# A two-group decoder block on eight cores: x and y laid out tile by tile, norm sums at other places, 17 of 22 down products ahead of the last gate

## Chip, cores and metric

One Trainium2 chip, all 8 cores of it, each running the same program on its own 2,048 tokens; nothing is exchanged between cores. The metric is the device time in microseconds (us) of the slowest core, and the median over runs. "TensorE" (PE in the profile) does the matrix products, "VectorE" is DVE, "ScalarE" is ACT, GpSimd is POOL and SyncE is SP. The last two only issue transfers here.

## What is computed

The reference is a decoder block of width 1024 over 2 x 8192 tokens. Cut to what matters:

```python
h = rmsnorm(x, g_pre_mix) * (1 + sc1) + sh1
proj = h @ w_in                       # u_pool, u_x, u_b, u_c, z_a, z_b: 6 x 1024 columns
y_a = grouped(multiscale_pool(u_pool) @ w_pool) * pool_scale
y_b = (u_b * causal_dwconv(u_c * u_x, conv_w, conv_b)) @ w_bout
merged = sigmoid(z_a) * y_a + sigmoid(z_b) * y_b
x = x + gt1 * rmsnorm(merged @ w_o, g_post_mix)
h = rmsnorm(x, g_pre_ffn) * (1 + sc2) + sh2
up = causal_dwconv(h @ w_up, ffn_conv_w, ffn_conv_b)      # 2 x 2816 columns
ff = (gelu(gate) * val) @ w_down
x = x + gt2 * rmsnorm(ff, g_post_ffn)
```

sh1, sc1, gt1, sh2, sc2, gt2 are `c @ w_ada + b_ada`. The four rmsnorms are called 1 to 4 below, in this order.

## The kernel before

**Tiling.** A core works its 2,048 tokens off as two groups (`g` = 0, 1) of 1,024 tokens plus a 17-token halo. A group has three token tiles (`n` = 0, 1, 2) of about 342 columns. Features lie on the 128 partitions, in 8 chunks `c` of 128; the hidden width 2,816 is 22 chunks `f`. A product of one output chunk and one token tile is 8 matmuls (22 in down), and its result takes one PSUM bank of 8.

**Banks.** `take` (L310) gives out the banks round robin: the product at place i of TensorE's program uses the bank of the product at place i-8 and waits until that one's reader has freed it. So the place of a product in the program decides whose reader it waits for.

**Norm sums.** `ones(which, g, n)` (L339) sums 1,024 squares per token with 8 matmuls against a matrix of ones; it waits for the squares of ScalarE (`SQA`) and of VectorE (`SQD`). `rs` on ScalarE (L519) makes the reciprocal root out of it (Ln, then Exp). For norms 1 and 3 VectorE multiplies by it (`prenorm_x`, L813) and ScalarE scales and shifts (`prenorm_h`, L528); for norms 2 and 4 VectorE does two operations per chunk (`postnorm`, L894), of which the second adds into X.

**Stages of a group.** Mixing (pool, convolution, gates), then a stage in which `ZB` (gate b), `bo` (w_bout) and `wo` (w_o) run tile by tile with norm 2 and norm 3 between them (L444 to L467), then up with a convolution and gelu, and then down. Every engine has one fixed order of instructions, written out by hand, and waits on semaphores.

**Down** (L492 to L515). The hidden products of chunk f are ready when VectorE has written `GBUF` chunk f (L1064). TensorE first adds up FS = 14 of the 22 products of eight (c, n) pairs ("early", in all 8 banks), waits for chunk 21, adds the other 8, then goes on: norm sum `ones(1, 1, 0)` of the next group's tile 0, down (2,2), chunk 3 for all tiles, and then chunks 4 to 7 tile by tile, with the next group's `ones(1, 1, n)` and this group's `ones(4, g, n)` between them. The results are copied out by ScalarE where c+n is even and by VectorE where it is odd (`evac4`).

**x of the next group.** SP streams it tile by tile into a buffer `XST` of one tile (L1132). Its space is free only when the last gate is done, so tile 0 is issued after chunk 21 of `GBUF`; tile n is issued when `prenorm_x` has read tile n-1. ScalarE takes seven of the eight squares of a tile and VectorE one (`squares1` L540, `square1` L786). Weights go through a ring of 13 slots, loaded by POOL in the order of use (L1109), each as soon as the slot's last product is done. `xT` is [group, 1024, 1041] in memory, so a tile's row on one partition is 8 pieces of 342 or 357 floats, and one load has 1,024 pieces; `yT` likewise.

**The end.** In group 1 the last tile's output is stored chunk by chunk (L1159), after `postnorm4(1, 2)`.

## Time and profile before

| what | us |
|---|---|
| median of 3 runs | 1078.05 |
| lowest and highest run | 1077.59, 1115.68 |
| profiled execution, its own time | 1075.32 |
| its span, core 2 (slowest) | 1073.7 |
| span of the fastest core (4) | 1065.2 |

The profile is that of core 2. Its span is what lies between its first and last instruction; 1.6 us of the execution lie around it. A row of the timeline gives the start in us from the span's start, the length, the engine, the line of the code, and in brackets how long the engine was idle before and what ended that. The mean granted TensorE clock was 0.984 to 0.987 on all cores.

### The profile page before, as it was taken

What the parts mean: (1) busy time and instruction counts of PE and PEld (TensorE: products, weight loads), DVE (VectorE), ACT (ScalarE), POOL (GpSimd) and SP (SyncE); (2) the same over time, 40 slices, a digit from 0 to 9 for tenths busy, and PEclk for the clock granted to TensorE, in tenths of its full rate; (3) what the DMA queues carried; (4) which work ended last, traced back from release to release, by engine and by line L of the source; (5) the groups of instructions that cost most, each with busy time, mean ns of one, the idle gap of its engine ahead of it and who ended that gap; (6) DMA issues with size and microseconds to landing.
All of it is one profiled execution on the core that took longest, in us unless ns stands there. A gap on an engine that the chain in (4) does not pass through costs nothing.

```text
span 1073.7 us, 19598 instructions; the slowest of 8 cores (1065.2 to 1073.7 us)
## 1 busy us (share of the span) xinstructions
PE 977.4 (91%) x6912; PEld 646.6 (60%) x6912; DVE 669.9 (62%) x977; ACT 525.0 (49%) x960; POOL 91.1 (8%) x175
## 2 busy tenths in 40 slices
PE   1389989999889999998779999999988999999995
PEld 1156656666556666665446666666655666666663
DVE  1367844535555898994265786453655589899136
ACT  1353312124666887874245332223457688786122
POOL 4000111000100111001001001000010000000000
PEclk9999999999999999999898999999999999999998
DMA  9994099940480954427569808641157183331205
GB/s 168 217 171 83 11 160 172 174 76 14 77 147 8 150 94 76 67 41 138 108 141 200 224 22 134 126 77 19 20 85 133 16 143 61 55 56 28 42 1 157
DMA packets 38127, 104.44 MB, mean 97 GB/s; under 512 B 3312, under 2 KB 15776, under 8 KB 38032
## 3 DMA queue, kind: packets, MB, share of 16 engines
q0 software_dynamic: 25008, 86.06, 47.7%
q1 hardware_dynamic: 13024, 17.12, 5.5%
q8 instruction: 58, 0.95, 0.3%
q14 instruction: 37, 0.30, 0.1%
HBM read 176.57 MB, written 8.39 MB: 172 GB/s over the span
## 4 chain that ended last, share of the span: by engine, by line
PE 77%; DMA 6%; DVE 6%; issue 6%; ACT 4%; POOL 0%; DVEq 0%; ACTq 0%; SPq 0%; POOLq 0%
PE ps L327 68%; PE ps L394 9%; DMA ring<-w_ada 3%; DMA aS<-xT 2%; DMA ring<-w_in 2%; DVE aS L900 1%; DVE aT L820 1%; DVE aS L951 1%; PE ps L335 1%; DVE aG L1064 1%; DVE aS L955 1%; ACT aT L523 0%; ACT aH L612 0%; ACT aH L619 0%; ACT aH L536 0%
## 5 line engine op out<-in xcount | busy, mean ns | idle before, releaser
L327 PE MATMUL ps<-aH,ring 128*128 128x342 bf16 (+1 forms) x4416 | 658.1, 309 | 5.9 <-DMA ring<-w_in 5.9
L327 PEld LDWEIGHTS ps<-aH,ring 128*128 128x128 bf16 x4416 | 427.7, 97 | 222.7 <-issue 7.2
L394 PE MATMUL ps<-aG,ring 128*128 128x342 bf16 (+1 forms) x1056 | 159.4, 313 | 6.9 <-DVE aG L1064 6.9
L394 PEld LDWEIGHTS ps<-aG,ring 128*128 128x128 bf16 x1056 | 104.6, 99 | 60.7 <-issue 7.5
L327 PE MATMUL ps<-aG,ring 128*128 128x342 bf16 x768 | 119.3, 307 | 2.5 <-ACT aS L569 2.5
L327 PEld LDWEIGHTS ps<-aG,ring 128*128 128x128 bf16 x768 | 74.1, 97 | 40.3 <-issue 3.2
L581 ACT ACTIVATE aS<-ps 128x342 f32<-128x342 f32 x156 | 62.8, 453 | 31.9 <-PE ps L327 28.6
L327 PE MATMUL ps<-aH,ones 128*128 128x342 bf16 (+1 forms) x144 | 29.6, 358 | 50.5 <-ACT aH L547 21.9
L900 DVE TENSOR_TENSOR aS<-aS,aT 128x342 f32<-128x342 f32 (+1 forms) x96 | 48.1, 508 | 23.7 <-ACT aT L526 23.7
L536 ACT ACTIVATE aH<-aT,mod,der 128x342 bf16<-128x342 f32 (+1 forms) x72 | 43.3, 665 | 33.9 <-DVE ctf L971 19.7
L1002 DVE TENSOR_TENSOR aS<-ps,aS 128x342 f32<-128x342 f32 (+1 forms) x48 | 24.7, 515 | 55.7 <-PE ps L327 55.7
L581 ACT ACTIVATE aG<-ps 128x342 f32<-128x342 f32 x108 | 44.7, 454 | 28.7 <-PE ps L327 28.2
L852 DVE TENSOR_TENSOR aG<-aG 128x1040 f32<-128x1040 f32 (+3 forms) x40 | 49.5, 1237 | 13.6 <-ACT aG L552 11.1
L569 ACT ACTIVATE aS<-ps 128x342 f32<-128x342 f32 x48 | 21.2, 457 | 74.4 <-PE ps L327 74.4
L677 ACT ACTIVATE aS<-ps 128x342 f32<-128x342 f32 (+1 forms) x48 | 21.9, 456 | 66.2 <-PE ps L327 66.2
L904 DVE SCALAR_TENSOR_TENSOR aX<-aS,der,aX 128x342 f32<-128x342 f32 (+1 forms) x96 | 53.6, 569 | 0.0
L820 DVE TENSOR_TENSOR aT<-aX,aT 128x342 f32<-128x342 f32 (+1 forms) x72 | 33.9, 513 | 30.2 <-ACT aT L526 24.1
L327 PEld LDWEIGHTS ps<-aH,ones 128*128 128x128 bf16 x144 | 14.7, 108 | 62.7 <-issue 54.3
L889 DVE TENSOR_TENSOR aS<-ps,aS 128x342 f32<-128x342 f32 x48 | 24.6, 513 | 42.5 <-PE ps L327 38.4
L1109 POOL DMA_DIRECT2D ring<-w_in x48 | 25.9, 548 | 281.6 <-PE ps L327 124.1
L682 ACT ACTIVATE aS<-aS,prm_s 128x1026 f32<-128x1026 f32 x16 | 19.9, 1243 | 60.4 <-DVE aS L1002 60.4
L1109 POOL DMA_DIRECT2D ring<-w_up x44 | 23.3, 529 | 284.1 <-PE ps L327 278.1
(80 smaller groups left out, 909.1 us busy)
## 6 DMA issues: line engine op xcount, KB each, us to landing
ring<-w_in POOLq DMA_DIRECT2D x48, 512.0 KB, 17.2
ring<-w_up POOLq DMA_DIRECT2D x44, 512.0 KB, 8.5
ring<-w_ada POOLq DMA_DIRECT2D x24, 512.0 KB, 23.4
ring<-w_down POOLq DMA_DIRECT2D x32, 352.0 KB, 4.4
yT<-aX SPq DMA_DIRECT2D x3, 1368.0 KB, 11.2
ring<-w_bout POOLq DMA_DIRECT2D x8, 512.0 KB, 14.2
ring<-w_o POOLq DMA_DIRECT2D x8, 512.0 KB, 8.2
aX<-xT POOLq DMA_DIRECT2D x2, 1368.0 KB, 37.1
```

Source lines behind the costliest of these rows:

```text
L327: m = e.matmul(ps[:, 0:cols], l, r, start=i == 0, stop=i == len(pairs) - 1)
L394: m = e.matmul(ps[:, 0:wide(n, XO)], wd(g, c, f), gb(f, n), start=f == 0, stop=f == NFF - 1)
L536: a = e.activation(hv(c, n, first), TT[c % 3][:, 0:wide(n, first)], AF.Identity, bias=mod(shcol + c), scale=der(acol + c))
L581: e.activation(part(RR[s][v], n, XM), bank("up", g, f, v, n)[:, 0:wide(n, XM)], AF.Copy).then_inc(*RE.on("up", g, f, v, n))
L677: e.activation(part(UX[c % 2], n, XV), bank("ux", g, c, n)[:, 0:wide(n, XV)], AF.Copy).then_inc(*UXE.on("ux", g, c, n))
L820: e.tensor_tensor(TT[c % 3][:, 0:w], x, rst[:, 0:w], ALU.mult).then_inc(*XN.on(which, g, n, c))
L852: e.tensor_tensor(dst[:, lo:NT], src[:, lo:NT], src[:, lo - sh:NT - sh], ALU.add).then_inc(*PL.on(g, c, st))
L889: e.tensor_tensor(TMPB[i % 2][:, 0:w], bank("bo", g, n, c)[:, 0:w], SIGB[i % 4][:, 0:w], ALU.mult).then_inc(*BM.on("bo", g, n, c))
L900: e.tensor_tensor(ov(c), ov(c), rst[:, 0:w], ALU.mult).then_inc(*ON.on(which, g, n, c))
L904: e.scalar_tensor_tensor(x, ov(c - 1), der(scol + c - 1), x, ALU.mult, ALU.add).then_inc(*XR.on(which, g, n, c - 1))
L1002: e.tensor_tensor(part(VV[s], n, XV), bank("uc", g, c, n)[:, 0:wide(n, XV)], part(UX[s], n, XV), ALU.mult).then_inc(*VE.on("uc", g, c, n))
L1109: e.dma_start(out=RING[s][:, 0:cols], in_=dr[wname][b]).then_inc(*WL[s].on(tag, by=16))
```

## The change

- `xT` is [group, 128, 8 x 1041] and `yT` [group, 128, 8 x 1024] in memory, tile after tile, and within a tile chunk after chunk. A partition's row of a tile is one piece of 10.9 or 11.4 KB; one load has 128 of them. The host packs and unpacks.
- FS goes from 14 to 17.
- In the stage of w_bout and w_o, `ones(3, g, 0)` moves from behind the `wo` products of tile 1 to behind the first `bo` and `ZB` of tile 2; `ones(2, g, n-1)` moves from c = 0 to c = 1; up(g, 2, 0) moves ahead of `ones(2, g, 2)`, and ScalarE's `r_evac(g, 2, 0)` ahead of `rs(2, g, 2)`.
- In down, `ones(1, 1, 1)` moves from behind c = 6 to behind c = 7 of tile 0; `ones(1, 1, 2)` from behind c = 5 to behind c = 6 of tile 2; `ones(4, g, 1)` from c = 4 to c = 5 of tile 2 (`ones(4, g, 0)` stays at c = 4 of tile 1).
- All eight squares of the next group's tiles are ScalarE's. Its squares of tile 1 come behind c = 6 instead of c = 4, and `rs(1)` and `prenorm` of tile 1 behind the squares of `ones(4, g, 0)`, on both engines.
- VectorE's `postnorm4(g, 1)` comes in two parts: chunks 0 to 3 behind the copy of (5, 2), the rest behind the squares of tile 2.

```diff
-FS = 14
+FS = 17
...
-                e.wait_ge(*SQD.at(which, g, n))
+                if which != 1 or g == 0:
+                    e.wait_ge(*SQD.at(which, g, n))
...
-                        if n >= 1 and c == 0:
+                        if n == 2 and c == 0:
+                            ones(3, g, 0)
+                        if n >= 1 and c == 1:
                             ones(2, g, n - 1)
...
-                    if n == 1:
-                        ones(3, g, 0)
...
                 up(g, 1, 0)
+                up(g, 2, 0)
                 ones(2, g, 2)
-                for f in range(2, FP):
+                for f in range(3, FP):
...
                         down(g, c, n)
-                        if n >= 1 and c == 4:
+                        if n == 0 and c == 7 and g + 1 < NG:
+                            ones(1, g + 1, 1)
+                        if n >= 1 and c == 3 + n:
                             ones(4, g, n - 1)
-                        if n == 0 and c == 6 and g + 1 < NG:
-                            ones(1, g + 1, 1)
-                        if n == 2 and c == 5 and g + 1 < NG:
+                        if n == 2 and c == 6 and g + 1 < NG:
                             ones(1, g + 1, 2)
...
-                for c in range(NCH - 1 if g > 0 else 4):
+                for c in range(NCH if g > 0 else 4):
                     a = e.activation(hv(c, n, 0), xin(g, n, c), AF.Square)
...
                 r_evac(g, 1, 0)
+                r_evac(g, 2, 0)
                 rs(2, g, 2, RSB[0])
-                r_evac(g, 2, 0)
...
                         evac4(g, c, n)
-                        if more and n == 0 and c == 4:
+                        if more and n == 0 and c == 6:
                             squares1(g + 1, 1)
-                        if more and n == 0 and c == 6:
-                            rs(1, g + 1, 1, RSA[1])
-                            prenorm_h(1, g + 1, 1, 0, 0)
-                        if n >= 1 and c == 4:
+                        if more and n == 2 and c == 4:
+                            squares1(g + 1, 2)
+                        if n >= 1 and c == 3 + n:
                             rs(4, g, n - 1, RSB[(n - 1) % 2])
-                            if more and n == 2:
-                                squares1(g + 1, 2)
...
                     squares4(g, n)
+                    if more and n == 0:
+                        rs(1, g + 1, 1, RSA[1])
+                        prenorm_h(1, g + 1, 1, 0, 0)
...
-                        if n >= 1 and c == 4:
-                            postnorm4(g, n - 1)
-                            if more and n == 2:
-                                square1(g + 1, 2)
+                        if n == 1 and c == 4:
+                            postnorm4(g, 0)
+                        if n == 2 and c == 5:
+                            postnorm4(g, 1, 0, 4)
                     square4(g, n)
+                    if more and n == 0:
+                        for k in range(NCH):
+                            prenorm_x(1, g + 1, 1, k, RSA[1], 0, 0)
+                    if n == 2:
+                        postnorm4(g, 1, 4, NCH + 1)
...
-                dst = XST[:, 0:NCH * w].rearrange("p (c t) -> p c t", c=NCH)
-                e.dma_start(out=dst, in_=src).then_inc(*XSL.on(n, by=16))
+                lo, hi = NCH * TB[n], NCH * TB[n + 1]
+                e.dma_start(out=XST[:, 0:hi - lo], in_=xT[g][:, lo:hi]).then_inc(*XSL.on(n, by=16))
...
-                dst = yT[g].rearrange("(c p) t -> p c t", p=128)[:, :, lo - XO:hi - XO]
+                dst = yT[g][:, NCH * (lo - XO):NCH * (hi - XO)].rearrange("p (c t) -> p c t", c=NCH)
```

## Rows read from the trace of the kernel before

**Rows 1.** The page, part 1: busy us, share of the span, instructions.

```profile
PE 977.4 (91%) x6912; PEld 646.6 (60%) x6912; DVE 669.9 (62%) x977; ACT 525.0 (49%) x960; POOL 91.1 (8%) x175
```

**Rows 2.** Span and mean granted TensorE clock of each core.

```profile
core 2: 1073.7 us, clock 0.984
...
core 5: 1068.6 us, clock 0.984
```

**Rows 3.** The waits of TensorE: line, releaser, us in total, times, longest.

```profile
PE ps L327 <- ACT aH L547: 21.9, 2, 15.5
...
PE ps L335 <- DMA ring<-w_ada: 15.8, 6, 2.9
```

**Rows 4.** Timeline of TensorE, core 2, down of group 0: start us, us, instruction.

```profile
468.12 16.37 PE L394 MATMUL ps<-aG,ring 128*128 128x340 bf16 x112
487.74 10.87 PE L394 MATMUL ps<-aG,ring 128*128 128x340 bf16 x64 [3.25 <-DVE aG L1064]
498.50 1.38 PE L327 MATMUL ps<-aH,ones 128*128 128x357 bf16 x8
...
528.52 2.44 PE L327 MATMUL ps<-aH,ones 128*128 128x342 bf16 x8 [6.38 <-ACT aH L547]
...
539.76 1.32 PE L327 MATMUL ps<-aQ,ones 128*128 128x340 bf16 x8 [2.02 <-ACT aQ L635]
...
564.55 2.44 PE L327 MATMUL ps<-aH,ones 128*128 128x342 bf16 x8 [6.20 <-DVE aH L793]
...
574.36 2.60 PE L327 MATMUL ps<-aH,ring 128*128 128x357 bf16 x16
```

**Rows 5.** The same on core 5: the sum for tile 1, with no wait.

```profile
523.32 1.32 PE L327 MATMUL ps<-aH,ones 128*128 128x342 bf16 x8
```

**Rows 6.** Timeline of all engines, core 2, entry of down, group 0.

```profile
486.37 1.22 DVE L1064 TENSOR_TENSOR aG<-aS 128x1024 bf16<-128x1024 f32 x1
...
493.48 1.06 POOL L1109 DMA_DIRECT2D ring<-w_down  x2 [24.13 <-PE ps L394]
495.18 2.85 ACT L547 ACTIVATE aH<-aS 128x357 bf16<-128x357 f32 x7 [10.10 <-PE ps L394]
```

**Rows 7.** The streamed tiles of x (SP, L1136): issue to landing.

```profile
DMA to landing us min/median/max: 6.4/7.4/18.3
```

**Rows 8.** The page, part 3: queue, packets, MB, share of 16 engines.

```profile
q0 software_dynamic: 25008, 86.06, 47.7%
q1 hardware_dynamic: 13024, 17.12, 5.5%
```

**Rows 9.** Timeline of TensorE on core 2, stage of w_bout and w_o, group 0.

```profile
275.35 1.32 PE L327 MATMUL ps<-aH,ones 128*128 128x342 bf16 x8 [1.66 <-ACT aH L619]
...
288.41 1.32 PE L327 MATMUL ps<-aG,ring 128*128 128x342 bf16 x8 [1.27 <-ACT aS L569]
...
304.81 1.32 PE L327 MATMUL ps<-aH,ones 128*128 128x342 bf16 x8 [2.29 <-ACT aH L619]
...
313.75 1.32 PE L327 MATMUL ps<-aH,ones 128*128 128x342 bf16 x8 [0.64 <-DVE aH L917]
```

**Rows 10.** Timeline of ScalarE on core 2 in the same stage.

```profile
281.29 1.79 ACT L536 ACTIVATE aH<-aT,mod,der 128x342 bf16<-128x342 f32 x3
...
286.51 1.28 ACT L569 ACT_TABLE_LOAD   x1
```

**Rows 11.** Timeline of TensorE on core 2, entry of down, group 1.

```profile
995.12 39.72 PE L394 MATMUL ps<-aG,ring 128*128 128x340 bf16 x262 [3.60 <-DVE aG L1064]
```

**Rows 12.** Timeline of all engines on core 2, the end.

```profile
1060.18 0.93 DVE L935 TENSOR_TENSOR aQ<-aS 128x342 bf16<-128x342 f32 x2
...
1061.37 1.34 PE L327 MATMUL ps<-aQ,ones 128*128 128x342 bf16 x8 [1.72 <-DVE aQ L935]
...
1065.37 0.51 DVE L900 TENSOR_TENSOR aS<-aS,aT 128x342 f32<-128x342 f32 x1
...
1066.28 0.51 DVE L900 TENSOR_TENSOR aS<-aS,aT 128x342 f32<-128x342 f32 x1
```

More of the change, by code:

```diff
@@ L786, in square1 @@
             def square1(g, n):
-                if g == 0:
-                    e.wait_ge(*XF[n].at(g))
-                else:
-                    e.wait_ge(*XSL.at(n))
-                    e.wait_ge(*FULL.at("up", g - 1, NFF - 1, 1, NTILE - 1))
-                for c in range(NCH - 1 if g > 0 else 4, NCH):
+                e.wait_ge(*XF[n].at(g))
+                for c in range(4, NCH):
                     m = e.tensor_tensor(hv(c, n, 0), xin(g, n, c), xin(g, n, c), ALU.mult)
@@ L936, in square4, with postnorm4 @@
                 m.then_inc(*SQD.on(4, g, n))
-            def postnorm4(g, n):
-                if g == 0 and n == 0:
-                    e.wait_ge(*DERS.at(3))
-                for c in range(NCH):
-                    e.wait_ge(*of_dn(g, c, n).at("dn", g, c, n))
-                for c in range(NCH + 1):
+            def postnorm4(g, n, k0=0, k1=NCH + 1):
+                if k0 == 0:
+                    if g == 0 and n == 0:
+                        e.wait_ge(*DERS.at(3))
+                    for c in range(NCH):
+                        e.wait_ge(*of_dn(g, c, n).at("dn", g, c, n))
+                for c in range(k0, k1):
                     postnorm(4, g, n, c, lambda k: os4(k, n), RSB[n % 2], 24, XO)
@@ L1085, in _ @@
                         evac4(g, c, n)
-                        if more and n == 0 and c == 4:
-                            square1(g + 1, 1)
-                        if more and n == 0 and c == 6:
-                            for k in range(NCH):
-                                prenorm_x(1, g + 1, 1, k, RSA[1], 0, 0)
-                        if n >= 1 and c == 4:
-                            postnorm4(g, n - 1)
-                            if more and n == 2:
-                                square1(g + 1, 2)
-                    square4(g, n)
+                        if n == 1 and c == 4:
+                            postnorm4(g, 0)
+                        if n == 2 and c == 5:
+                            postnorm4(g, 1, 0, 4)
+                    square4(g, n)
+                    if more and n == 0:
[3 more added lines that the diff above has]
+                        postnorm4(g, 1, 4, NCH + 1)
                     if more and n == 2:
@@ L1161, in _ @@
                 e.wait_ge(*XR.at(4, 1, 2, c))
-                e.dma_start(out=yT[1][128 * c:128 * (c + 1), lo - XO:hi - XO],
+                first = NCH * (lo - XO) + c * (hi - lo)
+                e.dma_start(out=yT[1][:, first:first + hi - lo],
                             in_=xs(2, c, XO)).then_inc(*ST[2].on(*((1,) if c == NCH - 1 else (1, c)), by=16))
@@ L1222, in _host_inputs @@
             lo = max(start, 0)
-            xT[g][:, lo - start:] = x[b, lo:start + NT, :].T
+            cols = np.zeros((NCH, 128, NT), np.float32)
+            cols[:, :, lo - start:] = x[b, lo:start + NT, :].T.reshape(NCH, 128, -1)
+            for n in range(NTILE):
+                t = cols[:, :, TB[n]:TB[n + 1]].transpose(1, 0, 2)
+                xT[g][:, NCH * TB[n]:NCH * TB[n + 1]] = t.reshape(128, -1)
         for p in range(CW):
@@ L1248 @@
         for g in range(NG):
-            out[b, t0 + g * GT:t0 + (g + 1) * GT, :] = y[g].T
+            for n in range(NTILE):
+                lo, hi = max(TB[n], XO) - XO, TB[n + 1] - XO
+                t = y[g][:, NCH * lo:NCH * hi].reshape(128, NCH, hi - lo)
+                out[b, t0 + g * GT + lo:t0 + g * GT + hi, :] = t.transpose(2, 1, 0).reshape(hi - lo, D)
     return out
```

18 lines of the change are left out of this document (7 added, 11 removed).

## Prediction, made before the changed kernel ran

> **What bounds the kernel now.** I read the page first: TensorE is busy 91% of the span and no other engine passes 62% [rows 1]. So the time is TensorE's work plus its idle stretches and what its clock loses after them, and every step below asks one thing: when is TensorE ready for the next product, and when is that product released? The clocks of all cores next: 0.984 on cores 2 and 5 alike, so no core is throttled more than another, and the metric takes the slowest, core 2 at 1073.7 [rows 2]. The waits of TensorE show where the change can act: squares by ScalarE, and at the start the loads of w_ada [rows 3]. The timeline puts the waits in order of time. In down of group 0 there are four: 3.25, 6.38, 2.02 and 6.20 us [rows 4]. A long wait costs more than itself: the 8 matmuls behind 6.38 and 6.20 took 2.44 us each time against 1.32 elsewhere [rows 4], which is the 1.2 GHz level for the 2.4 GHz one. One matmul at full clock is 16.37/112 = 0.146 us. From the sum at 564.55 to the first product of group 1 at 574.36 lie 52 matmuls, 7.6 us at that rate; they took 9.8, so the wait of 6.20 cost 2.2 more. The wait of 3.25 cost 10.87 - 64 x 0.146 = 1.5 more [rows 4].
>
> **1. 17 of 22 at the entry.** Down starts at 468.12. 8 x 17 = 136 products take 19.8 us, to 488.0; the last chunk of GBUF ends at 486.37 + 1.22 = 487.6 [rows 4, 6]. So the wait for it and its slow clock go: -4.8 us. But the next instruction in TensorE's order is the norm sum of the next group's tile 0. TensorE is through the other 40 products at 468.1 + 176 x 0.146 = 493.8. The sum needs the squares; ScalarE began them at 495.18, when x had landed, 7.4 us after the issue [rows 6, 7]. Seven took 2.85 us, so eight take 3.3. The sum also needs the bank of down (0,0), which ScalarE copies only after the squares: 0.5 more. That is 499.0, where the sum ran at 498.50 before [rows 4]; VectorE, freed of its square, cannot help, since (0,0) is ScalarE's. The load moves in two ways. Its 1,024 pieces are 64 per DMA engine; the SP queue's 13,024 packets filled 5.5% of 16 x 1073.7 us, 0.073 us each, so 4.6 us [rows 8]. POOL's queue wrote 86.06 MB in 47.7% of the same, 10.5 bytes per ns and engine, and most of it reads twice what it writes, some 21 in; at that rate 91 KB per engine take 4.3 us, and I take at most 1 us off, with the shorter list of pieces in it. Against it, two ring loads went out at 493.48, when down (0,2) was done, behind the x load [rows 6]; now (0,2) is done at 488 + 15 x 0.146 = 490.2, in the middle of it. I take 0.8 us later in all, between 1 earlier and 3 later. The sum then runs at 499.8, after a wait of 6.0, with 2.2 of slow clock: an effective 502.0 against 498.5, +3.5 us net. The FS change does not save its 4.8; the bound only passes from the gate to the load of x.
>
> **2. Norm sum of tile 1.** 6.38 us of wait and at least 1.1 of slow clock, 1.6 taken [rows 4]. It hangs on the load of x, which took 18.3 us with ring loads beside it and 6.4 without [rows 7]; core 5 had no such wait [rows 5]. The sum moves one product group (22 x 0.146 = 3.2 us) back, and the load gets larger packets beside the ring's. What is left is ScalarE: copy of (6,0), then eight squares, 0.5 + 3.3 = 3.8 against 3.2 of cover, a wait of 0.6. Net -7.4 us on core 2, +0.6 on cores like 5.
>
> The Trainium skill (DMA: Bandwidth & Descriptors, Queues, rings and completion order) says that an engine takes turns between queue rows packet by packet, by which an x load of long rows gets more of each turn. The same page (Specifications) puts line rate at 512 bytes and more, by which rows of 1.4 KB gain nothing from being joined; that is the rival "layout gives nothing" below. The trace has 0.073 us for 1.3 KB, which is below what the other queue's packets reach.
>
> **3. Norm sum 4 of tile 0.** Its wait of 2.02 [rows 4]: ScalarE did rs and prenorm of tile 1 ahead of its squares. Now these come behind, and the squares (2.4 us) are done 2.4 us after ScalarE's squares of tile 1, under the 4.4 us of a sum and a product group. -2.0 us.
>
> **4. Norm sum of tile 2.** 6.20 + 2.2 [rows 4]. It waited for VectorE's square, behind all 7.4 us of postnorm4. Now ScalarE does all eight squares at c = 4, and two product groups, 7.6 us with the sum between them, cover 3.3. -8.4 us. The stall has a successor: prenorm_x of tile 2 is now behind VectorE's copy of (7,2) (0.5), two squares (0.9) and five chunks of postnorm (0.91 each, the step of [rows 12]: 4.2), and takes 4.7. ScalarE waits there in prenorm_h, and behind it stands the copy of group 1's first product. That copy would end 11.3 us after down ends; TensorE reaches the product that needs its bank, eight places on, at 8 x 1.17 = 9.4. +2.1 us.
>
> Sum for down of group 0 on core 2: +3.5 - 7.4 - 2.0 - 8.4 + 2.1 = -12.2 us.
>
> **5. The stage of w_bout and w_o, twice.** It seems to save the waits of 1.66 and 0.64 [rows 9]. But the norm sum 2 of tile 1 also moves. Before, TensorE idled from 273.7 to 275.35; the sum 2 began 3.5 us later, at 278.8, and freed a chain on ScalarE: rs, six prenorms from 281.29, a table load at 286.51, then the sigmoid that frees ZB c = 2; TensorE waited for it with the eleventh product, to 288.41 [rows 9, 10]. Now the order from 273.7 is bo, ZB, sum 3, bo, ZB, sum 2: sum 2 begins at 273.7 + 5 x 1.165 = 279.5, 0.7 later. The sigmoid frees the bank 0.7 later, and by place i-8 the bank is now wanted by ZB c = 5, the tenth product from the start, not by bo c = 4, the eleventh. TensorE arrives there at 273.7 + 9 x 1.165 = 284.2 and goes on at 289.1: a wait of 4.9 us in place of 1.66 + 1.27, one product earlier. bo c = 4 starts at 290.2, not 288.4: +1.8, and +2.0 of slow clock, as after every wait above 3 us in [rows 4] and the like. The next wait of 2.29 [rows 9] takes 1.0 of it back; it is set by TensorE's own fourth wo product and ScalarE's queue and shrinks no further than about 1.4. The 0.64 is covered by up(g, 2, 0), as ScalarE is in prenorm_h meanwhile. +1.8 + 2.0 - 1.0 - 0.6 = +2.1 us per group, +4.2 in all. The ends: -2.3 per group if the sigmoid is not late, +3.8 if nothing is taken back.
>
> **6. Entry of down, group 1.** 3.60 of wait and 39.72 - 262 x 0.146 = 1.5 of slow clock go, 0.2 stays since the 136 products end with the gate [rows 11]. No x load here. -4.9 us.
>
> **7. The end.** VectorE's squares end at 1061.1 as before [rows 12], but five chunks of postnorm4(1) stand in front of postnorm4(2): to 1065.3, where it began at 1064.0. +1.3. SP stores tile 1 then, ahead of the chunks of tile 2, and 2.8 MB leave in the last 10 us instead of half. I take +2.0, between 1.3 and 5.
>
> **8. The start.** TensorE waits for w_ada behind the first x load [rows 3]. The piece count falls there too, 1 us of 4.6 as in step 1 at most 2; but the sum of tile 2 hangs on ScalarE and VectorE. -1.0, between 0 and -3. Later x and y transfers have hundreds of us of cover.
>
> **Sum.** -12.2 + 4.2 - 4.9 + 2.0 - 1.0 = -11.9 us: core 2 ends at 1061.8. Core 5 lacks the 8.0 of step 2 but had slow clock in two other places, so it gains about 7 and ends at 1061.5; the slowest core is at 1062 in either case. The profiled execution was 1075.3 for a span of 1073.7, so 1063.4; the median of the runs is 2.7 above it, so 1078.05 - 11.9 = 1066 us.
>
> **Rivals.**
> *The moves of step 5 are free* (the sigmoid is not late): -4.6 in place of +4.2, so 1057. For it: the waits are there to be had; against it: the count of banks. 0.12.
> *That, and x lands in time for step 1* (wait gone, -4.8 in place of +3.5): 1049. Against it: 493.8 for TensorE and 495.2 for the landing before a single square. 0.08.
> *Layout gives nothing*: the load of tile 1 still takes 18.3, of which the move hides 3.2; 3 us of wait and 1.6 of clock come back, the start gives nothing: +5.6, 1072. Core 5 has it only in part. 0.15.
> *Slower than before*: the new layout slows each transfer. One us more for a tile costs four (step 1, the start, and two tiles at the end), so it decides when a tile takes over 4.6 + 11.9/4 = 7.6 us of transfer. At twice 4.6 it is +18.4, so 1084.6. For it: y rows are now 32,768 bytes apart, a round number, and eight cores read and write at once; against it: nothing in the trace. 0.05. The Trainium skill (DMA: Bandwidth & Descriptors, Latency and other measured facts) has copies at half rate for row pitches of 4 MiB; no run here shows a pitch that large.
>
> **Numbers.** Forecast 0.60, its own range 1061 to 1071 from the bounds of steps 1, 7 and 8. The range 1056 to 1075 takes in the free moves and the layout that gives nothing. 2% of 1078, about what a measurement of this kernel can tell from no change, is 21.6 us, so faster begins at 1056.5: the double rival and a share of the single one, 0.12. Slower by over 2% would need 1099.6: 0.01. Within: 0.87.
>
> **What would show it.** Right: no wait for L1064 in either group; one of 5 to 7 us in front of the norm sum of tile 0 for L547; under 1 us for tile 1; none of 6 us for tile 2; in each group a wait near 4.9 for L569 with slow matmuls behind it; about 2 us early in group 1; x tile 1 landing in under 13 us. Wrong: a sum of tile 0 without a wait, or no wait for L569. The number fails most likely by the x load of step 1 or by the clock in step 5.

## The result, and the profile after

The changed kernel took 1068.29 and 1068.82 us, the kernel before on the same chip 1077.8 (median of 5). The ratio is 0.9918, 95% interval 0.9894 to 0.9942: about 9 us less, inside 2%. (Three more runs of the changed kernel, 1094 to 1248 us, and one of the kernel before, 1116 us, had some cores at a lower clock; all ratios here leave such runs out.) The forecast was 1066 us, the range 1056 to 1075.

The page of the changed kernel, its part 1 and part 3. TensorE's busy time is what it was [rows 1]; x and y now go in fewer, longer packets [rows 8].

```profile
PE 978.3 (92%) x6912; PEld 648.1 (61%) x6912; DVE 669.6 (63%) x974; ACT 525.3 (49%) x963; POOL 90.1 (8%) x175
...
q0 software_dynamic: 24336, 86.06, 47.5%
q1 hardware_dynamic: 4960, 17.12, 5.1%
```

The cores of the changed kernel. The slowest is now core 0; core 2, which set the time before [rows 2], is the fastest.

```profile
core 0: 1067.3 us, clock 0.979
...
core 2: 1058.2 us, clock 0.982
core 3: 1066.5 us, clock 0.979
...
core 5: 1059.3 us, clock 0.985
```

TensorE's waits on core 0: in total, times, longest. No wait for L1063 (L1064 before) is left; L571 (the sigmoid) and L628 (ScalarE's copy of down's results) are new as long waits.

```profile
PE ps L327 <- DVE aH L791: 13.9, 2, 7.8
PE ps L327 <- ACT aS L571: 9.5, 2, 4.8
PE ps L327 <- ACT aS L628: 7.5, 1, 7.5
...
PE ps L327 <- ACT aG L554: 1.4, 1, 1.4
```

One core misleads here, so I cut every core's TensorE timeline at the same instructions and took means over the eight: from 0 to the first `bo` product; to the last norm sum 3; (up, 137.8 us in every kernel); down to group 1's first product; to group 1's first `bo`; to its last norm sum 3; (up, 136.2); down of group 1 to the last norm sum; to the end.

| us | start | bo/wo 0 | down 0 | mixing 1 | bo/wo 1 | down 1 | end | mean span | slowest |
|---|---|---|---|---|---|---|---|---|---|
| before | 213.7 | 114.7 | 102.0 | 150.7 | 114.3 | 86.2 | 13.3 | 1068.7 | 1073.7 |
| after | 217.0 | 117.4 | 90.5 | 152.2 | 116.7 | 80.8 | 13.8 | 1062.4 | 1067.3 |
| difference | +3.3 | +2.7 | -11.5 | +1.5 | +2.4 | -5.4 | +0.5 | -6.3 | -6.4 |

So 16.9 us were gained in the two downs, and 10.4 given back at five other places.

Down of group 0 in the changed kernel, timeline of TensorE on core 0. These rows answer to [rows 4].

```profile
508.27 2.55 PE L327 MATMUL ps<-aH,ones 128*128 128x357 bf16 x8 [7.52 <-ACT aS L628]
510.61 26.92 PE L395 MATMUL ps<-aG,ring 128*128 128x342 bf16 x176
538.19 1.32 PE L327 MATMUL ps<-aH,ones 128*128 128x342 bf16 x8 [0.66 <-ACT aH L549]
...
542.54 1.32 PE L327 MATMUL ps<-aQ,ones 128*128 128x340 bf16 x8
...
564.01 1.33 PE L327 MATMUL ps<-aH,ones 128*128 128x342 bf16 x8
```

The gate wait is gone and the sum of tile 0 waits instead: 7.52 us here, 3.45 to 7.52 on the eight cores. What it waits for last is ScalarE's copy (L628), which stands behind the squares. Tile 1 waits 0.66, tile 2 and norm 4 not at all.

The same place on all engines, core 0. x is issued at 494.67, two ring loads 3.0 us behind it; ScalarE has waited for x until 504.56.

```profile
494.67 0.33 SPq L1131 DMA_DIRECT2D aS<-xT  x1
...
497.68 1.06 POOL L1106 DMA_DIRECT2D ring<-w_down  x2 [21.32 <-PE ps L395]
...
504.56 3.23 ACT L549 ACTIVATE aH<-aS 128x357 bf16<-128x357 f32 x8 [12.48 <-DMA aS<-xT]
507.69 1.46 ACT L628 ACTIVATE aS<-ps 128x340 f32<-128x340 f32 x4
```

Core 1 has the same distance of 3.0 us between the two issues, and its x is there 4.0 us sooner (5.72 us after its issue, 9.75 on core 0):

```profile
490.77 0.33 SPq L1131 DMA_DIRECT2D aS<-xT  x1
...
493.77 1.06 POOL L1106 DMA_DIRECT2D ring<-w_down  x2 [21.32 <-PE ps L395]
...
496.63 3.23 ACT L549 ACTIVATE aH<-aS 128x357 bf16<-128x357 f32 x8 [8.46 <-DMA aS<-xT]
```

The cores go in pairs here: of 0 and 1, 2 and 3, 4 and 5, 6 and 7, one has x after 5.67 to 5.90 us and the other after 7.92 to 9.75, and the slow one is the one that issues its x later, counted from its own first instruction (1.6 to 6.0 us later here, mostly from its start). In the kernel before it is the same (6.25 to 6.39 against 7.25 to 7.66, the slow ones being 0, 2, 5 and 7), and in the profiles of the eleven kernels below in all pairs but one, of which both cores had x after 5.8. Which core of a pair is the slow one changes from profile to profile. Why two neighbours differ, no run shows.

The stage of w_bout and w_o on core 0, where [rows 9] stood: one wait of 4.76 us with half the clock behind it in place of 1.66 and 1.27. The waits of 2.29 and 1.29 are those of the kernel before, unchanged.

```profile
291.98 2.44 PE L327 MATMUL ps<-aH,ring 128*128 128x342 bf16 x8 [4.76 <-ACT aS L571]
...
310.94 1.53 PE L327 MATMUL ps<-aH,ones 128*128 128x342 bf16 x8 [2.29 <-ACT aH L621]
...
337.34 1.32 PE L327 MATMUL ps<-aH,ones 128*128 128x342 bf16 x8 [1.29 <-ACT aH L621]
```

And the start, which no step of mine had lengthened. First the kernel before, core 0: timeline of TensorE, then the windows 55 to 62 and 135 to 160 us (busy time and count of each engine, granted clock, DMA share, GB/s).

```profile
50.77 4.93 PE L327 MATMUL ps<-aH,ring 128*128 128x357 bf16 x16 [2.77 <-DMA ring<-w_in]
56.81 1.32 PE L327 MATMUL ps<-aH,ones 128*128 128x342 bf16 x8 [1.11 <-DVE aH L793]
...
55.00:62.00 7.00, 5.89 (x39) 3.56 (x38) 3.90 (x10) 3.45 (x7) 0.00 (x0) 1.00 1.04 167
135.00:160.00 25.00, 20.45 (x166) 13.90 (x167) 10.39 (x17) 5.22 (x8) 2.67 (x5) 1.00 1.03 164
```

The changed kernel, the same rows.

```profile
48.76 2.74 PE L327 MATMUL ps<-aH,ring 128*128 128x357 bf16 x16
57.61 2.44 PE L327 MATMUL ps<-aH,ones 128*128 128x342 bf16 x8 [6.10 <-DVE aH L791]
...
55.00:62.00 7.00, 4.39 (x16) 2.38 (x17) 2.80 (x8) 2.34 (x6) 0.00 (x0) 0.57 1.05 170
135.00:160.00 25.00, 21.84 (x156) 13.57 (x155) 9.45 (x16) 4.19 (x6) 3.76 (x8) 0.86 1.04 161
```

The first two products no longer wait for w_in. They are done earlier, but the norm sum of tile 2 hangs on VectorE's squares and cannot start earlier. One wait of 6.10 stands where two of 2.77 and 1.11 stood, and the clock is at the 1.2 GHz level behind it. Over the eight cores the wait in front of this sum grew from 1.34 to 5.13 us, the sum from 1.46 to 2.44, and the granted clock from 55 to 62 us fell from 0.97 to 0.58, from 135 to 160 us from 0.98 to 0.93. The idle time between this sum and the first `bo` stayed (2.8 us in both): all that the stretch lost, 3.0 us, is clock.

The loss from 135 to 160 us stands behind a wait for w_in. Core 0, first before, then changed:

```profile
143.58 10.65 PE L327 MATMUL ps<-aH,ring 128*128 128x344 bf16 x72 [3.46 <-DMA ring<-w_in]
...
145.62 13.51 PE L327 MATMUL ps<-aH,ring 128*128 128x344 bf16 x72 [2.65 <-DMA ring<-w_in]
```

A wait of 1.8 us or more for w_in stands there on four cores before (two of them lost clock) and on seven in the changed kernel (five lost it). Other kernels with the same start lost clock there on one core (sigmoid early) to seven (layout alone), so this part goes by the execution as well.

### The profile page after: what moved, and what is told of

It reads as the page before. It is cut to its first block, busy times and chain, and to the rows that moved or that the text cites. A ratio compares the mean times of both kernels' runs of the same rounds, so it can differ in the third digit from the quotient of the medians.

```text
span 1067.3 us, 19589 instructions; the slowest of 8 cores (1058.2 to 1067.3 us)
## 1 busy us (share of the span) xinstructions
PE 978.3 (92%) x6912; PEld 648.1 (61%) x6912; DVE 669.6 (63%) x974; ACT 525.3 (49%) x963; POOL 90.1 (8%) x175
## 4 chain that ended last, share of the span: by engine, by line
PE 85%; DMA 5%; DVE 3%; issue 3%; ACT 2%; POOL 0%; DVEq 0%; ACTq 0%; SPq 0%; POOLq 0%
PE ps L327 73%; PE ps L395 12%; DMA ring<-w_ada 3%; DMA ring<-w_in 1%; DMA aS<-xT 1%; DVE aS L898 1%; PE ps L335 1%; ACT aH L549 1%; DVE aT L818 1%; ACT aH L538 0%; DVE aH L791 0%; POOL ring L1106 0%; ACT aH L621 0%; DVE aG L1063 0%; ACT L571 0%
## 5 line engine op out<-in xcount | busy, mean ns | idle before, releaser
L395 PE MATMUL ps<-aG,ring 128*128 128x342 bf16 (+1 forms) x1056 | 155.6, 309 | 0.0
L327 PE MATMUL ps<-aG,ring 128*128 128x342 bf16 x768 | 121.6, 312 | 0.0
L850 DVE TENSOR_TENSOR aG<-aG 128x1040 f32<-128x1040 f32 (+3 forms) x40 | 49.5, 1238 | 13.9 <-ACT aG L554 11.4
L571 ACT ACTIVATE aS<-ps 128x342 f32<-128x342 f32 x48 | 21.3, 456 | 75.1 <-PE ps L327 75.1
L898 DVE TENSOR_TENSOR aS<-aS,aT 128x342 f32<-128x342 f32 (+1 forms) x96 | 48.2, 510 | 14.2 <-ACT aT L528 14.2
L926 DVE COPY aS<-ps 128x342 f32<-128x342 f32 (+1 forms) x24 | 12.3, 514 | 66.2 <-PE ps L395 66.2
## 6 DMA issues: line engine op xcount, KB each, us to landing
yT<-aX SPq DMA_DIRECT2D x3, 1368.0 KB, 12.7
ring<-w_bout POOLq DMA_DIRECT2D x8, 512.0 KB, 12.6
```

Of the source, the lines that this page charges most:

```text
L327: m = e.matmul(ps[:, 0:cols], l, r, start=i == 0, stop=i == len(pairs) - 1)
L395: m = e.matmul(ps[:, 0:wide(n, XO)], wd(g, c, f), gb(f, n), start=f == 0, stop=f == NFF - 1)
L850: e.tensor_tensor(dst[:, lo:NT], src[:, lo:NT], src[:, lo - sh:NT - sh], ALU.add).then_inc(*PL.on(g, c, st))
L898: e.tensor_tensor(ov(c), ov(c), rst[:, 0:w], ALU.mult).then_inc(*ON.on(which, g, n, c))
```

## The experiments

Each is an edit of the kernel before or of the changed one. All the stage means, worked out as above; a row is one execution, the mean over its eight cores:

| us | start | bo/wo 0 | down 0 | mixing 1 | bo/wo 1 | down 1 | end | mean span | slowest |
|---|---|---|---|---|---|---|---|---|---|
| layout alone | 217.3 | 114.8 | 100.2 | 150.7 | 114.4 | 86.6 | 12.8 | 1070.8 | 1074.7 |
| all but layout | 215.4 | 117.4 | 91.7 | 152.2 | 117.2 | 80.8 | 14.2 | 1062.9 | 1068.8 |
| bo/wo sums back | 216.5 | 114.0 | 90.3 | 152.2 | 113.5 | 80.8 | 14.0 | 1055.3 | 1061.0 |
| sigmoid early | 216.0 | 112.8 | 90.7 | 152.2 | 112.0 | 80.8 | 13.7 | 1052.2 | 1057.8 |
| FS = 14 | 217.4 | 117.4 | 87.8 | 152.2 | 117.3 | 85.9 | 15.9 | 1068.0 | 1071.8 |
| tile 0's sum late | 217.2 | 117.3 | 87.2 | 152.2 | 117.5 | 80.8 | 15.9 | 1062.0 | 1066.4 |
| start's sum late | 216.1 | 117.2 | 90.1 | 152.2 | 117.1 | 80.8 | 14.2 | 1061.6 | 1066.6 |
| norm 4 back | 218.2 | 117.2 | 90.2 | 150.7 | 117.0 | 80.8 | 12.6 | 1060.5 | 1066.6 |
| four edits | 215.7 | 112.6 | 85.7 | 150.7 | 112.6 | 80.8 | 12.5 | 1044.6 | 1050.1 |
| and tile 1's sum | 215.2 | 112.6 | 85.9 | 150.7 | 112.1 | 80.8 | 12.5 | 1043.7 | 1047.5 |
| and norm 4's sum | 216.4 | 112.4 | 83.2 | 152.2 | 112.1 | 80.8 | 12.9 | 1044.0 | 1045.6 |

How far to trust a column: seven kernels have the same code and layout up to the first `bo` (after, layout alone, sums back, sigmoid early, FS = 14, tile 0's sum late, norm 4 back), and their starts are 216.0 to 218.2. So a difference of 1 us in the start says nothing by itself. Where the code is the same, down 0 repeats within 90.1 to 90.7, bo/wo 0 within 0.2, bo/wo 1 within 116.7 to 117.5, and the end only within 13.7 to 15.9. Six kernels rest on one time each: bo/wo sums back 1062.5 us, FS = 14 1073.3, tile 0's sum late 1068.0, start's sum late 1068.1, norm 4 back 1068.2 and the four edits 1051.6. Times of one kernel differ by 2 us and more (1046.0 to 1049.5 for the last one below), so with these the argument rests on the stages and the waits, not on the time.

### Layout alone, and all but the layout

The kernel before with the new layout of x and y, everything else as it was:

```diff
-    xT = dram("xT", [NG, D, NT])
+    xT = dram("xT", [NG, 128, NCH * NT])
```

> The kernel before with the new layout of x and y and nothing else. Theory (the layout helps where an x load runs beside ring loads and costs at the start): the wait for the squares of tile 1 in down of group 0, 4 to 6 us on three of eight cores before, is gone on all; the first weights of w_in land earlier, so TensorE does the first products sooner, idles 4 to 6 us instead of 1 to 3 before the norm sum of tile 2 at about 57 us, and that sum runs at the 1.2 GHz level on all cores (2.44 us for 8 matmuls) where it did so on one. From that sum to the first bo product: mean over the cores 158 to 160 against 156.8 before. Down of group 0 from its first product to the first product of group 1: mean 98 to 100 against 102.0. Ratio 0.997 to 1.001. Rival 1 (the layout gives nothing anywhere): all stages as before, ratio 1.000, waits of tile 1 on some cores as before. Rival 2 (the layout is most of the gain of the changed kernel): ratio 0.992 to 0.995.

The changed kernel with the old layout:

```diff
-    xT = dram("xT", [NG, 128, NCH * NT])
+    xT = dram("xT", [NG, D, NT])
```

> The changed kernel with the old layout of x and y. Theory: from the norm sum of tile 2 to the first bo product a mean of 157 us (159.8 in the changed kernel), the sum at about 57 us at full clock on most cores; in down of group 0 the load of tile 0 now runs beside the ring's w_down loads with short pieces, so its sum waits 1 to 4 us longer than the 3.5 to 7.5 of the changed kernel, and the load of tile 1 may miss its 3.2 us of cover on one or two cores. Both together cancel: ratio to the kernel before 0.990 to 0.994. Rival (the layout costs nothing at the start, its loss there is chance of the clock): 159 to 160 us in that stage here too, and a ratio of 0.995 or more since the help in down is lost.

Measured: 0.9982 (0.9965 to 0.9999) and 0.9942 (0.9927 to 0.9958) of the kernel before. The layout is worth 0.2% either way (0.9918 against 0.9942 in the changed kernel, with intervals that overlap). The stages show why so little: it takes 1.8 us off down 0 (102.0 to 100.2; in the changed kernel 1.2, 91.7 to 90.5) and gives that or more back at the start. With the old layout the starts are 213.7 and 215.4, with the new one 217.1 in the mean of the seven. The wait in front of the sum of tile 2 tells the layouts apart more clearly: 1.34 and 1.78 us in the mean with the old one, 4.1 to 5.1 with the new.

Both theories were too neat. With the layout alone the waits at tile 1 in down did not go: they fell from 2.0 to 0.9 us in the mean, 2.37 at most, on five cores. The early sum ran at the 1.2 GHz level throughout on five cores of eight, not on all, and the stretch from it to the first `bo` took 160.2 us. With the old layout in the changed kernel that stretch took 158.0, half way between theory (157) and rival (159 to 160), and the sum ran at full clock on three cores; the sum of tile 0 waited 1.3 us longer in the mean, 6.3 for 5.0.

What it does to the transfer: tile 0 of group 1 landed in 6.2 to 7.7 us before, 6.9 in the mean of the cores, and in 6.6 with the layout alone; with FS = 17, where ring loads come sooner, in 8.5 with the old layout and 7.2 with the new. The floor fell from 6.2 to 5.7, and core 2's worst tile from 18.3 [rows 7] to 14.3. The whole queue's share fell from 5.5% of 1073.7 us [rows 8] to 5.1% of 1067.3, that is 59.1 to 54.4 us per DMA engine, with bytes unchanged. The Trainium skill (DMA: Bandwidth & Descriptors, Specifications) puts line rate at 512 bytes and more: the trace agrees, with 8% between pieces of 1.4 and of 11 KB. Most of the help comes where ring loads run beside it: 1.3 us of 8.5 in the mean, 0.6 on the faster core of a pair and 2.0 on the slower. The same page (Queues, rings and completion order) says that an engine takes turns packet by packet; that this is the reason, no run here shows.

### The sums of the w_bout and w_o stage

The changed kernel with the norm sums of this stage at their old places; up(g, 2, 0) stays ahead of `ones(2, g, 2)`, and the wait of 0.64 stays away.

```diff
-                        if n == 2 and c == 0:
-                            ones(3, g, 0)
-                        if n >= 1 and c == 1:
+                        if n >= 1 and c == 0:
                             ones(2, g, n - 1)
...
+                    if n == 1:
+                        ones(3, g, 0)
```

> The changed kernel with the norm sums of the w_bout and w_o stage back in their places of before; up(g, 2, 0) stays ahead of the sum. Theory (the places cost 2.1 us per group by the bank that ZB c = 5 then waits for): the wait of 4.76 us for the sigmoid is gone, waits of 1.66, 1.27 and 2.29 are back, the sum behind up(g, 2, 0) waits for nothing; from the first bo product to the last norm sum 3 the mean is 114.0 in both groups against 117.4 and 116.6; the span of the slowest core is 5 us shorter than that of the changed kernel. Rival (free moves; the 4.76 is a wait that would fall elsewhere anyway): 116 to 117 stays.

Measured: 1062.53 us; the stages are 3.4 and 3.2 us shorter than in the changed kernel. The waits of 1.66 and 1.27 [rows 9] are back, with full clock behind them. Timeline of TensorE, core 0 of this kernel:

```profile
274.89 1.32 PE L327 MATMUL ps<-aH,ones 128*128 128x342 bf16 x8 [1.66 <-ACT aH L621]
...
287.95 1.32 PE L327 MATMUL ps<-aG,ring 128*128 128x342 bf16 x8 [1.28 <-ACT aS L571]
```

Next the other cure: leave the sums where the change put them, and let ScalarE free the bank sooner.

```diff
                     if n >= 1:
+                        sig_b(g, n, 2)
+                    if n == 2:
+                        rs(3, g, 0, RSA[0])
+                    if n >= 1:
-                        if n == 1:
-                            sig_b(g, n, 2)
                         rs(2, g, n - 1, RSB[(n - 1) % 2])
-                    for c in range(3 if n == 1 else 2, NCH):
+                    for c in range(3 if n >= 1 else 2, NCH):
```

> The changed kernel with ScalarE's sigmoid of ZB c = 2 of tile 2 ahead of rs(3, g, 0), as it already is for tile 1; TensorE's order is that of the changed kernel. Theory (the wait of 4.76 hangs on this one bank): it is gone, a wait of about 1 us for the sigmoid of c = 3 at bo c = 5 takes its place, without slow clock; from the first bo product to the last norm sum 3 a mean of 113 us in both groups against 117.4 and 116.6, and a ratio to the kernel before of 0.984 to 0.987. Rival (the chain norm sum, rs, six prenorms, table load bounds the stage whichever bank is asked for): a wait of 4 us or more stands at bo c = 5 instead, the stage stays at 116 to 117, ratio 0.991 to 0.993.

Measured: 0.9834 (0.9817 to 0.9852), stages 4.6 and 4.7 us shorter than in the changed kernel. Timeline of TensorE, core 0: the table load and the roots are still in ScalarE's queue, but the first bank that hangs on them is asked for one product later and is 1.27 us late in place of 4.76. The wait of 1.66 is gone too, as it was in the changed kernel. So with the sigmoid early the moved sums give what they were moved for: 112.8 and 112.0 us against 114.0 and 113.5 with the sums at their old places.

```profile
290.57 1.32 PE L327 MATMUL ps<-aG,ring 128*128 128x342 bf16 x8 [1.27 <-ACT aS L571]
...
297.97 4.81 PE L327 MATMUL ps<-aG,ring 128*128 128x342 bf16 x32 [0.26 <-DVE aG L890]
```

This settles the mechanism of step 5: it was not that a sum moved, but whose reader the bank at place i-8 belongs to.

### 17 or 14 products at the entry

```diff
-FS = 17
+FS = 14
```

> The changed kernel with FS = 14 again, nothing else. Theory (the entry of down is bound by whatever is last, gate or x load; the longer entry only passes the bound on in group 0): the gate wait returns, 3 to 3.6 us in both groups, with slow matmuls behind it; in group 0 the norm sum of tile 0 then waits 0 to 4 us in place of 3.45 to 7.52, since TensorE gets there 4 to 5 us later while x lands when it did; down of group 0 is 90 to 93 us against 90.5 in the mean over the cores, down of group 1 86 against 80.8. Rival (each group gains its 4.8 us from FS): down of group 0 is 95.3.

Measured: down 1 is 5.1 us longer, as expected. Down 0 is not longer but 2.7 us shorter, below the 90 to 93 of the theory and the 95.3 of the rival. Timeline of TensorE, core 2 of this kernel:

```profile
492.23 11.10 PE L395 MATMUL ps<-aG,ring 128*128 128x340 bf16 x64 [3.25 <-DVE aG L1063]
503.16 1.38 PE L327 MATMUL ps<-aH,ones 128*128 128x357 bf16 x8
```

Two short waits (3.25 us for the gate, then 0 to 1.28 for ScalarE) leave the sum at full clock, where FS = 17 has one long wait and slow products behind it: 2.2 of the 2.7 us. The other 0.5 us is the start of the sum, 30.2 us after down's first product in the mean against 30.6 with FS = 17. With FS = 14 the two ring loads leave 5.9 us after x on four cores (498.08 against 492.17 on core 2) and 4.2 on the others, with FS = 17 they leave 3.0 us after it; x lands in 6.2 us in the mean in place of 7.2. That gain is the slower core of each pair alone: 5.9 to 6.9 us in place of 7.9 to 9.75, where the faster one stays at 5.8 to 5.9 (5.7 to 5.9 with FS = 17). So the change of FS is worth +2.7 us in group 0 and -5.1 in group 1: a slower entry in one group, paid for by the other.

### The sum of tile 0 later

Two product groups more ahead of the sum, ScalarE's squares behind its copy of (2,0).

```diff
-                if g + 1 < NG:
-                    ones(1, g + 1, 0)
                 down(g, 2, 2)
                 for c in range(3, NCH - TAILC):
                     for n in range(NTILE):
                         down(g, c, n)
+                        if g + 1 < NG and (c, n) == (3, 0):
+                            ones(1, g + 1, 0)
```

> The changed kernel, but ScalarE squares the next group's tile 0 behind its copy of (2,0), and the norm sum of tile 0 comes behind down(3,0): 44 more products lie ahead of it, 6.4 us. Theory (the sum waits for the landing of x and then for the squares in ScalarE's queue): the wait in front of it falls from 3.45 to 7.52 us to 0 to 2 us (longest on cores 0 and 3, where x landed last), its half clock goes on most cores, and down of group 0 falls from 90.5 to 84 or 85 us in the mean. Rival (the bank is what holds it, or the delay is handed on to tile 1, whose load is issued only when tile 0 has been read): the wait stays at 3 us or more, or one of 4 to 6 us appears in front of the sum of tile 1, and down stays above 88 us.

Measured: down 0 is 87.2, 3.3 less than in the changed kernel, between the two theories. The wait at tile 0 is gone on seven cores (0.96 on core 3), but 1.4 to 4.65 us appeared at tile 1, which the rival had said. Core 4 of this kernel, TensorE and then ScalarE:

```profile
504.23 1.38 PE L327 MATMUL ps<-aH,ones 128*128 128x357 bf16 x8
...
529.33 2.44 PE L327 MATMUL ps<-aH,ones 128*128 128x342 bf16 x8 [4.65 <-ACT aH L549]
...
525.94 3.13 ACT L549 ACTIVATE aH<-aS 128x342 bf16<-128x342 f32 x8 [3.88 <-DMA aS<-xT]
```

The load of tile 1 is issued only when `prenorm_x` has read tile 0, so the distance from sum to sum is a chain of its own; taking 6.4 us of products out of it uncovers it.

### The start's sum later

```diff
-                    if n == 0:
-                        ones(*((4, g - 1) if g > 0 else (1, g)), NTILE - 1)
+                    if n == 0 and g > 0:
+                        ones(4, g - 1, NTILE - 1)
                     for c in range(2):
                         proj("ZA", g, c, n, XM)
+                    if n == 0 and g == 0:
+                        ones(1, g, NTILE - 1)
```

> The changed kernel, but in group 0 the norm sum of tile 2 comes behind the two ZA products of tile 0 instead of ahead of them. Theory (the start is longer than before because the first products run earlier and TensorE then idles 4 to 6 us in front of this sum and runs slowly behind it): the wait falls by 2.3 to about 2.6 us, the sum runs in 1.3 in place of 2.44 us on at least half of the cores, and the time to the first bo product (217.0 in the mean) falls by 3 to 4 us. Rival (the chain of tile 2 decides: squares, sum, root, prenorm, all of it behind VectorE): the first product of tile 2, four products behind the sum, then waits 1.5 us or more, and only 1 to 2 us are gained.

Measured: the wait fell from 5.13 to 2.27 us in the mean and the sum from 2.44 to 1.73, but 1.22 us of new waits appeared at the first product of tile 2 (0.49 to 2.04), and the start is only 0.9 us shorter: the rival, if with shorter waits than the 1.5 it named. Core 2 of this kernel, with the longest of them:

```profile
58.39 1.32 PE L327 MATMUL ps<-aH,ones 128*128 128x342 bf16 x8 [1.93 <-DVE aH L793]
...
66.41 8.87 PE L327 MATMUL ps<-aH,ring 128*128 128x342 bf16 x48 [2.04 <-DVE aH L825]
```

The kernels with this edit start at 215.2 to 216.4 (four of them), the seven without it at 216.0 to 218.2, so about 1.2 us is real, and no more: tile 2's chain of squares, sum, root and prenorm sets the pace there.

### Norm 4 of tile 1 back

```diff
-                        if n >= 1 and c == 3 + n:
+                        if n >= 1 and c == 4:
                             ones(4, g, n - 1)
...
-                        if n == 2 and c == 5:
-                            postnorm4(g, 1, 0, 4)
...
-                    if n == 2:
-                        postnorm4(g, 1, 4, NCH + 1)
```

> The changed kernel with the norm sum 4 of tile 1, its root and postnorm4 of tile 1 whole back at c = 4 of tile 2, the squares of the next group's tile 2 by ScalarE behind the root. Theory (the halves of postnorm4 behind the squares of tile 2 make prenorm_x late at the start of group 1 and add five chunks in front of the last postnorm4): the wait of 1.36 us early in group 1 goes, that stage falls from 152.2 to 150.7 us in the mean; from the last norm sum to the end it takes 1 us less than 13.8; and no wait of over 1 us appears in front of the sum of tile 2 in down. Rival (that sum needs the room that the split gave): a wait of 1 to 3 us in front of it, down of group 0 longer by as much, and no gain in the sum of the stages.

Measured: mixing 1 fell to 150.7, the end to 12.6, and down 0 stayed (90.2). The later sum, root and postnorm of tile 1 brought nothing and cost both; the gain at tile 2 came from its squares on ScalarE and the sum's place behind c = 6, both of which this kernel keeps. The end is 12.5 to 12.9 in the four kernels with this edit and 13.7 to 15.9 in the seven others that have the change's end.

### All that helped, together

The four edits (sigmoid early, tile 0's sum late, start's sum late, norm 4 back):

> Four edits to the changed kernel at once, each tried alone before: the sigmoid of ZB c = 2 of tile 2 ahead of the root of norm 3, the sum of tile 0 behind down(3,0), the sum of tile 2 at the start behind the ZA products, and norm 4 of tile 1 back at c = 4. Theory (they act at different places, so their gains add): mean stages in order 57.5, 158.9, 112.8, 137.8, 87.2, 150.7, 112.0, 136.2, 80.8, 12.6, a mean span of about 1047 us. Rival (a stall that one of them moves is met by another, above all tile 1's sum in down, which already waits 1.4 to 4.6 us with the sum of tile 0 moved): down of group 0 stays above 89 us or a stage is 2 us above its value alone.

Measured: a mean span of 1044.6, where the stages forecast add up to 1046.5; the gains add. Down 0 is at 85.7, with 1.7 to 3.4 us of wait at tile 1 on every core. The next kernel moves that sum too:

```diff
-                        if n == 0 and c == 7 and g + 1 < NG:
+                        if n == 1 and c == 4 and g + 1 < NG:
                             ones(1, g + 1, 1)
-                        if n >= 1 and c == 4:
+                        if (n, c) == ((1, 5) if g + 1 < NG else (1, 4)) or (n, c) == (2, 4):
                             ones(4, g, n - 1)
```

> The four edits, and the sum of the next group's tile 1 one product later, behind down(4,1) in place of down(7,0), this group's norm sum of tile 0 behind down(5,1). Theory (with the sum of tile 0 moved, the landing of x tile 1, squares behind it, is what the sum of tile 1 waits for, by 1.4 to 4.6 us; one more product is 3.2 us): the wait is 0 to 1.5 us, the sum runs in 1.3 us, down of group 0 is 84 us in the mean, the mean span about 1044, and the ratio to the kernel before 0.973 to 0.978. Rival (VectorE copies down(4,1) only behind prenorm_x of tile 1, which now comes 3.2 us later, and a bank is late): a wait of over 1 us with VectorE's copy as its end appears in tile 1 or 2 of down, and down stays at 86 us or more.

Measured: 0.9751 (0.9731 to 0.9772). Tile 1 waits 0.78 us on one core and not at all on seven now, but down 0 is 85.9: nothing gained. The rival's form with another waiter: postnorm4 of tile 0 on VectorE runs one product later, its squares of tile 1 stand behind, and norm sum 4 of tile 1 waits. Core 5, TensorE and VectorE:

```profile
524.49 1.33 PE L327 MATMUL ps<-aH,ones 128*128 128x342 bf16 x8
...
542.31 1.33 PE L327 MATMUL ps<-aQ,ones 128*128 128x342 bf16 x8 [2.57 <-DVE aQ L935]
...
541.13 0.93 DVE L935 TENSOR_TENSOR aQ<-aS 128x342 bf16<-128x342 f32 x2
```

So that sum moves one product as well, in group 0:

```diff
-                        if (n, c) == ((1, 5) if g + 1 < NG else (1, 4)) or (n, c) == (2, 4):
+                        if n >= 1 and c == (5 if g + 1 < NG else 4):
                             ones(4, g, n - 1)
```

> The kernel of the last run, but in group 0 norm sum 4 of tile 1, its root and postnorm4 of tile 1 come behind c = 5 of tile 2 instead of c = 4. Theory (with the sum of tile 1 moved, postnorm4 of tile 0 on VectorE runs 3.2 us later and the squares behind it are what norm sum 4 of tile 1 waits for, 2.6 to 3.0 us; one more product covers it, but the chain behind it starts no earlier): that wait goes, down of group 0 falls from 85.9 to about 83.3 us, the wait of 1.36 us at the start of group 1 comes back (150.7 to 152.2), so 1.2 us are gained, a mean span of about 1042.5. Rival (the stall is handed on in full, to the start of group 1): that stage grows by 2.5 us or more and nothing is gained.

Measured: 0.9731 (0.9700 to 0.9761). Down 0 fell to 83.2 and mixing 1 rose to 152.2, both as expected, 1.2 us net; the start was 1.2 us longer in this execution, so the mean span shows nothing of it, and the two ratios cannot be told apart. The stall is now at its next place, 0.6 to 1.6 us before norm sum 4 of tile 2, early in group 1, and tile 1's sum waits again on five cores, 0.33 to 2.14 us. Core 0 of this kernel:

```profile
551.94 1.34 PE L327 MATMUL ps<-aQ,ones 128*128 128x342 bf16 x8 [1.33 <-DVE aQ L935]
```

Both kernels are 27 to 29 us faster than the one before, 18 to 20 faster than the change.

## Why the prediction was right, and where it was not

| step | forecast, core 2 | measured, core 2 | measured, mean |
|---|---|---|---|
| 8, start | -1.0 | -3.0 | +3.3 |
| 5, bo/wo stages | +2.1, +2.1 | +4.2, +2.7 | +2.7, +2.4 |
| 1 to 4, down 0 | -14.3 | -16.5 | -11.5 |
| 4, early in group 1 | +2.1 | +1.5 | +1.5 |
| 6, down 1 | -4.9 | -5.4 | -5.4 |
| 7, end | +2.0 | +1.0 | +0.5 |
| sum | -11.9 | -15.5 | -6.3 |

The forecast of the time was 2 to 3 us low of 1068.3 to 1068.8. Much of that closeness is luck: the sum was made for core 2, which gained 15.5, while the mean over the cores gained 6.3 and the slowest core 6.4. The sum of step 5 also has a slip: its terms give +2.2 per group, not +2.1.

**Step 1** was right in its claim, that the bound passes from the gate to the load of x, and FS = 14 shows it. The wait of 6.0 was mis-sized both ways: 3.5 to 3.7 us on four cores, where x landed in 5.7 to 5.9 us and I had taken 8.2, and 5.7 to 7.5 on the four where it landed in 7.9 to 9.75. So the sign of 5 to 7 us held on three cores of eight, and its releaser is the copy (L628), not the squares: the 0.5 for the copy stood in the step and not in the sign. The slow clock behind it came on all.

**Step 2** was right: a wait of 0.65 for ScalarE's queue on all cores, forecast 0.6. It paid only on the three cores that had the wait before (3.98, 6.38, 5.40 us on cores 0, 2, 7), so the mean gained less than core 2. **Step 3** was right: 1.22 to 2.44 us of wait before, none after.

**Step 4**: the wait of 6.20 went, by the squares on ScalarE, and had its successor early in group 1, with 1.36 to 1.38 us of wait for 2.1: the arrangement right, the size a little off. Norm 4 back shows that the later norm 4 of tile 1 (sum, root and the two parts of postnorm4) was its cause.

**Step 5** was right in place and order, and in the size of the wait: 4.76 us for a forecast of 4.9, in both groups, with 2.44 us for the 8 matmuls behind it. The stages lost 2.7 and 2.4 for 2.1. Two terms were off and partly cancel: of the 1.0 that I let the next wait take back there is nothing, as 2.29 stayed 2.29, and the slow clock cost about 1.5 for 2.0 (2.7, less 1.8 of waits, plus the 0.64 saved). The rival that these moves are free (1057) is excluded. **Step 6** was 0.5 small.

**Step 7** named a cause that norm 4 back bears out, five chunks of postnorm4(1) ahead of the last one. The end grew by only 0.5 us against the kernel before; over all profiles it is 14.5 in the mean of the seven with these chunks there and 12.7 in the mean of the six without, 1.8 us, near the 2.0. Two of the seven, at 15.9, make up much of that, and why they are longer is open.

**Step 8** failed. That "the sum of tile 2 hangs on ScalarE and VectorE" stood in it, and I drew from it only that the gain would be small, not that an earlier product in front of a sum that cannot move makes one long wait out of two short ones and costs the clock. It took 3.3 us in the one comparison, about 2.5 by the two starts with the old layout and the seven with the new, in place of the gain of 1.0. Part of it is the slow products behind the wait for w_in at 143 to 146 us; that the layout lengthens this wait is not shown.

**The rule of choosing core 2** was the other weakness. I made the sum for the slowest core of one execution. Its place there was its start (216.6 us against 210.8 to 216.3 on the others) and its x load, and neither stays with a core. Core 2 was the slower core of its pair before and the faster one after. Compared like with like, the four slower ones (0, 2, 5, 7 before; 0, 3, 4, 7 after) gained 5.6 us in the mean of the spans, the four faster ones 7.0. The rival "layout gives nothing" (1072) was not far off: the layout alone is worth 0.2% with an interval that reaches 0.01% short of nothing.

## What to carry to other kernels

Count cover in TensorE's own order: a wait ends when its chain ends, and work put earlier in front of it makes it longer, and a long one can cost clock as well (2.5 to 3.3 us at the start here); cure the chain (the sigmoid that frees the bank, the squares on the idle engine) rather than the place of the sum. When a sum or a root is moved, count eight products back and ask whose reader that bank has, for each product after it. And make the sum stage by stage over all cores: which core is the slowest, and so what it waits for, changed from execution to execution here.

## What was not expected of the hardware

The clock does not follow the length of one wait alone. A wait of 2.10 us was followed by a sum of 2.23 us (core 2, tile 0's sum late), one of 3.03 by a sum of 1.33 (core 0, tile 1's sum late too), and the latter lost it in the products behind: 44 took 8.22 us there and 6.54 on core 5. And the wait of 3.46 us in the kernel before (core 0, at 143.58) cost no clock, where one of 2.65 at the same place in the changed kernel did.

Ring loads behind a load of x did not delay it on every core: with two of 352 KB issued 3.0 us behind it, x (1.4 MB) landed in 5.7 to 5.9 us on one core of each pair, as with 4.2 or 5.9 us between them, and in 7.9 to 9.75 on the other, which had 5.9 to 6.9 with FS = 14. So what slows it is something that the two neighbours do not meet alike, and a core's own queues do not explain it alone; what it is stays open.

A table load of ScalarE stands in the trace with 1.28 us and nothing around it: in the kernel with the early sigmoid the last prenorm ends at 288.66, the load runs from 288.68, and the sigmoid starts at 289.97.

```profile
286.86 1.80 ACT L538 ACTIVATE aH<-aT,mod,der 128x342 bf16<-128x342 f32 x3 [1.62 <-DVE aT L818]
288.68 1.28 ACT L571 ACT_TABLE_LOAD   x1
289.97 1.50 ACT L571 ACTIVATE aS<-ps 128x342 f32<-128x342 f32 x4
```
